# A hybrid decoder trunk: RWKV inverses on 64x64 tiles of TensorE, and another layout of the experts' tokens

**Trace summary.** How to read it: one execution, slowest core, us unless ns; L and a number is a source line. 1 busy time by engine, 2 the same in 40 slices (tenths; PEclk the granted TensorE clock), 3 DMA queues, 4 the chain that set the end, 5 groups by cost and what they waited for, 6 DMA issues and landing times.

```text
span 1710.2 us, 17610 instructions
## 1 busy us (share of the span) xinstructions
PE 1295.2 (76%) x7438; PEld 773.4 (45%) x7438; DVE 429.6 (25%) x1085; ACT 177.6 (10%) x419; POOL 29.0 (2%) x81
## 2 busy tenths in 40 slices
PE   7999979899899687666767766968677567666655
PEld 6888868789864333212313312844433133222311
DVE  1354685455422511001001001072510011011000
ACT  2233111011110100000000001141100000000000
POOL 4000010000000000000000000000000000000000
PEclk9999998889899888888988776988798888899997
DMA  6642310001026599999999998550299999999996
GB/s 146 188 146 75 122 50 1 1 1 50 1 99 249 213 409 409 409 409 409 409 409 409 409 409 314 194 197 1 99 400 409 409 409 409 409 409 409 409 409 266
DMA packets 152410, 452.62 MB, mean 265 GB/s; under 512 B 18269, under 2 KB 50183, under 8 KB 152327
## 3 DMA queue, kind: packets, MB, share of 16 engines
q1 hardware_dynamic: 152327, 451.44, 68.2%
HBM read 450.37 MB, written 1.05 MB: 264 GB/s over the span
## 4 chain that ended last, share of the span: by engine, by line
PE 44%; DMA 43%; DVE 7%; SPq 3%; DVEq 2%; issue 2%; ACT 1%; ACTq 0%
DMA arena<-in_moe_w_gate 20%; DMA arena<-in_moe_w_up 20%; PE ps L578 6%; PE ps L935 6%; PE ps L873 5%; PE ps L728 5%; PE ps L615 4%; PE ps L781 3%; DMA arena<-in_moe_w_down 3%; PE ps L795 3%; PE ps L791 2%; SPq L302 2%; PE ps L842 1%; SPq L380 1%; PE ps L815 1%
## 5 line engine op out<-in xcount | busy, mean ns | idle before, releaser
L935 PE MATMUL ps<-arena 128*32 128x512 f32 x2048 | 319.6, 759 | 233.4 <-DMA arena<-in_moe_w_gate 133.2
L935 PEld LDWEIGHTS ps<-arena 128*32 128x32 f32 x2048 | 64.2, 126 | 476.2 <-issue 170.8
L962 PE MATMUL ps<-arena 128*32 128x512 f32 x1024 | 136.9, 678 | 58.1 <-DMA arena<-in_moe_w_down 50.6
L1719 DVE TENSOR_TENSOR arena<-arena,ps 128x512 f32<-128x512 f32 x16 | 11.0, 687 | 548.2 <-PE ps L935 548.2
L873 PEld LDWEIGHTS ps<-arena 128*128 128x128 f32 x512 | 123.2, 335 | 31.2 <-issue 18.5
L873 PE MATMUL ps<-arena 128*128 128x128 f32 x512 | 126.2, 409 | 12.4 <-DVE arena L1664 12.4
L578 PE MATMUL ps<-arena 128*128 128x256 f32 x576 | 129.8, 389 | 2.7 <-DVE arena L1255 1.6
L578 PEld LDWEIGHTS ps<-arena 128*128 128x128 f32 x576 | 112.2, 196 | 19.8 <-DVE arena L1255 2.3
L962 PEld LDWEIGHTS ps<-arena 128*32 128x32 f32 x1024 | 35.6, 118 | 142.2 <-DMA arena<-in_moe_w_down 73.4
L615 PE MATMUL ps<-arena 128*128 128x256 f32 x416 | 93.0, 380 | 2.1 <-DVE arena L1312 1.4
L728 PE MATMUL ps<-arena 128*128 128x512 f32 x192 | 86.1, 609 | 0.5 <-DVE arena L1778 0.5
(11 more groups left out here) (328 smaller groups left out, 1118.2 us busy)
## 6 DMA issues: line engine op xcount, KB each, us to landing
arena<-in_moe_w_gate SPq DMA_DIRECT2D x64, 2048.0 KB, 23.9
arena<-in_moe_w_up SPq DMA_DIRECT2D x64, 2048.0 KB, 23.8
arena<-in_moe_w_down SPq DMA_DIRECT2D x64, 2048.0 KB, 23.8
arena<-in_e_w_in SPq DMA_DIRECT2D x25, 1024.0 KB, 5.5
arena<-in_e_w_out SPq DMA_DIRECT2D x4, 2048.0 KB, 7.7
arena<-in_o_w_in SPq DMA_DIRECT2D x6, 1024.0 KB, 12.7
arena<-in_o_w_out SPq DMA_DIRECT2D x2, 2048.0 KB, 9.9
h<-in_x SPq DMA_DIRECT2D x1, 1024.0 KB, 5.3
```

The costliest lines, as they stand in the source:

```text
L935: i = pe.matmul(ps[32 * q:32 * q + 32, 4 + kind, :], xg[:, 2 * j + kk2, q * SLOTS:(q + 1) * SLOTS], w_up[place][:, q, kk2, :], start=(j == ...
L962: i = pe.matmul(ps[32 * q:32 * q + 32, 6 + half, :], hidT[:, j, q * SLOTS:(q + 1) * SLOTS], w_down[place][:, q, half * BANK:(half + 1) * B ...
```

**Old kernel.**

- median of 3 runs: 1717.05 us (1713.39 to 1717.12)
- profiled execution, its own time: 1711.93 us
- its span: 1710.2 us
- TensorE busy: 1295.2 us (76%)
- VectorE busy: 429.6 us (25%)
- DMA, mean over the span: 265 GB/s
- RWKV rounds: about 252 to 492 us
- DMA, 340 to 420 us: 1 GB/s
- DMA, 580 to 590 us (first gather of layer 0): 0 GB/s
- DMA, 1227 to 1236 us (first gather of layer 1): 0 GB/s
- DMA, 620 to 1000 us and 1250 to 1600 us: 409 GB/s
- granted TensorE clock, 340 to 360 us: 1.00
- granted clock, 305 to 315 us (solve): 0.50
- `over_rms` on VectorE (L1248), two instructions of 128x1024: 1.42 us

**Reference program.**

```python
def wkv7_scan(r, w, k, v, a, bb):
    def step(s, inp):
        r_t, w_t, k_t, v_t, a_t, b_t = inp
        sa = jnp.einsum("bhvk,bhk->bhv", s, a_t)
        s = s * w_t[:, :, None, :] + sa[..., None] * b_t[:, :, None, :] + v_t[..., None] * k_t[:, :, None, :]
        return s, jnp.einsum("bhvk,bhk->bhv", s, r_t)
...
    def run_block(args):
        tok, e = args
        xb = x_pad[tok]
        hb = jax.nn.silu(xb @ w_gate[e]) * (xb @ w_up[e])
        return hb @ w_down[e]
```

**Modification.** The two diagonal 64x64 blocks of each 128x128 matrix are now stacked on the partitions (rows 0 to 63 and 64 to 127) and each is inverted with 64x64 matmuls, whose tile of the array is its own quarter; five levels reach blocks of 64. The off-diagonal part of the 128 block is made once, by two groups of half-size matmuls, and kept in a new tile XE; GpSimd and ScalarE fill it, and the solve reads XT for the upper and XE for the lower rows. The masks are cut to the same form (`halves`, 12 x 64 a partition), built by GpSimd at the start. Separately, `hf` is stored plane by plane, so that the gather's weights are contiguous; VectorE writes it with a strided read. Two pairs of semaphores are merged.

```diff
-                for n in range(6):
+                for n in range(5):
                     for w in range(2):
                         for m in range(4):
                             c, hh = m // 2, m % 2
-                            i = pe.matmul(ps[:, b0 + 1, m * P:(m + 1) * P], bar[w][:, hh, c, 0, :], X[w][:, m, :],
-                                          start=True, stop=True)
+                            for q in halfs:
+                                i = pe.matmul(ps[q, b0 + 1, m * HD:(m + 1) * HD], bar[w][q, hh, c, 0, q], X[w][q, m, :],
+                                              start=True, stop=True, skip_group_check=True)
                         i.then_inc(S(f"lx{w}"), 1)
...
-                        if n < 5:
-                            for m in range(4):
-                                i = pe.matmul(ps[:, b0 + 2, m * P:(m + 1) * P], XT[w][:, m, :], TX[w][:, m, :],
-                                              start=True, stop=True)
-                            i.then_inc(S(f"xlx{w}"), 1)
                         for m in range(4):
-                            i = pe.matmul(ps[:, b0 + 3, m * P:(m + 1) * P], TX[w][:, m, :], XT[w][:, m, :],
-                                          start=True, stop=True)
+                            for q in halfs:
+                                i = pe.matmul(ps[q, b0 + 2, m * HD:(m + 1) * HD], XT[w][q, m, :], TX[w][q, m, :],
+                                              start=True, stop=True, skip_group_check=True)
                         i.then_inc(S(f"xlx{w}"), 1)
+                        for m in range(4):
+                            for q in halfs:
+                                i = pe.matmul(ps[q, b0 + 3, m * HD:(m + 1) * HD], TX[w][q, m, :], XT[w][q, m, :],
+                                              start=True, stop=True, skip_group_check=True)
+                        i.then_inc(S(f"xlx{w}"), 1)
+                for w in range(2):
+                    for m in range(4):
+                        c, hh = m // 2, m % 2
+                        i = pe.matmul(ps[low, b0 + 1, m * HD:(m + 1) * HD], bar[w][top, hh, c, 0, low], X[w][top, m, :],
+                                      start=True, stop=True, skip_group_check=True)
+                    i.then_inc(S(f"lx{w}"), 1)
+                for w in range(2):
+                    pe.wait_ge(S(f"lx_taken{w}"), pair * 6 + 6)
+                    for m in range(4):
+                        i = pe.matmul(ps[top, b0 + 2, m * HD:(m + 1) * HD], TX[w][low, m, :], XT[w][low, m, :],
+                                      start=True, stop=True, skip_group_check=True)
+                    i.then_inc(S(f"xlx{w}"), 1)
...
+                        if c == 0:
+                            pe.wait_ge(S(f"xe_ready{w}"), 2 * pair + 2)
                         for hh in range(2):
-                            i = pe.matmul(ps[:, b0 + 2 + hh, 0:HD], XT[w][:, 2 * c + hh, :], rhs[w][:, hh, c, :],
-                                          start=True, stop=True)
+                            pe.matmul(ps[top, b0 + 2 + hh, 0:HD], XT[w][top, 2 * c + hh, :], rhs[w][top, hh, c, :],
+                                      start=True, stop=True, skip_group_check=True)
+                        for hh in range(2):
+                            i = pe.matmul(ps[low, b0 + 2 + hh, 0:HD], XE[w][:, 2 * c + hh, :], rhs[w][:, hh, c, :],
+                                          start=True, stop=True, skip_group_check=True)
...
                         i = pe.matmul(ps[:, bank, k * P:(k + 1) * P],
-                                      hf[:, t, :].rearrange("p (f k) -> p k f", k=KD)[:, 4 * part + k, :],
+                                      hf[:, t, (4 * part + k) * P:(4 * part + k + 1) * P],
                                       sel[:, t, :], start=(t == 0), stop=(t == NT - 1))
...
                 for t in range(NT):
-                    i = tsc(dst[:, t, :], h[:, t, :], rstd[:, t:t + 1], None, ALU.mult)
+                    to, of = dst[:, t, :], h[:, t, :]
+                    if planes:
+                        to, of = to.rearrange("p (k f) -> p k f", k=KD), of.rearrange("p (f k) -> p k f", k=KD)
+                    i = tsc(to, of, rstd[:, t:t + 1], None, ALU.mult)
```

More of the change, by code:

```diff
@@ L123, in trunk @@
         mask_ar = sb("mask_ar", [P, 2, P])
-        mask_level = sb("mask_level", [P, 6, P])
-        mask_level_t = sb("mask_level_t", [P, 6, P])
         mask_pair = sb("mask_pair", [P, P])
+        halves = sb("halves", [P, 12, HD])
         band = sb("band", [P, 2 * P])
@@ L156, in trunk @@
         agate = m0.take(KD, T)
+        mask_level = dec.rearrange("p k t -> p (k t)")[:, 0:6 * P].rearrange("p (n t) -> p n t", t=P)
+        mask_level_t = dec.rearrange("p k t -> p (k t)")[:, 6 * P:12 * P].rearrange("p (n t) -> p n t", t=P)
         e2 = [m0.take(NT, P) for _ in range(2)]
@@ L199, in trunk @@
         bar = [rb.take(2, NT, 2, P) for _ in range(2)]
-        X = [rb.take(NT * 2, P) for _ in range(2)]
-        XT = [rb.take(NT * 2, P) for _ in range(2)]
-        TX = [rb.take(NT * 2, P) for _ in range(2)]
+        X = [rb.take(NT * 2, HD) for _ in range(2)]
+        XE = [rb.take(NT * 2, HD) for _ in range(2)]
+        XT = [rb.take(NT * 2, HD) for _ in range(4)][0:2]
+        TX = [rb.take(NT * 2, HD) for _ in range(4)][0:2]
         vtok = [rb.take(NT, P) for _ in range(2)]
@@ L463, in _ @@
             for t, v in ((ones, 1.0), (head_sum, 0.0), (head_mean, 0.0), (group_mean, 1.0 / 256),
-                         (upper, 1.0), (upper_strict, 1.0), (mask_level, 0.0), (mask_level_t, 0.0),
+                         (upper, 1.0), (upper_strict, 1.0), (dec[:, 0:6, :], 0.0),
                          (mask_pair, 0.0), (mask_ar, 1.0),
@@ L526, in _ @@
             pool.drain()
+            for half in range(2):
+                q, f = slice(HD * half, HD * half + HD), slice(HD * half, HD * half + HD)
+                pool.tensor_copy(halves[q, 0:5, :], mask_level[q, 0:5, f])
+                pool.tensor_copy(halves[q, 5:10, :], mask_level_t[q, 0:5, f])
+                pool.tensor_copy(halves[q, 10, :], mask_pair[q, f])
+                pool.tensor_copy(halves[q, 11, :], ident[q, f])
+                pool.drain()
             for dup, half in ((dup_even, 0), (dup_odd, 1)):
@@ L543, in _ @@
                     pool.wait_ge(S(f"solved{w}"), pair + 1)
-                    pool.tensor_copy(XT[w], bc(ident[:].unsqueeze(1), 4, P)).then_inc(S(f"x_reset{w}"), 1)
+                    pool.tensor_copy(XT[w], bc(halves[:, 11:12, :], 4, HD)).then_inc(S(f"x_reset{w}"), 1)
+                pool.drain()
+                for w in range(2):
+                    pool.wait_ge(S(f"x_level{w}"), pair * 11 + 11)
+                    pool.tensor_copy(XE[w][HD:P], XT[w][HD:P]).then_inc(S(f"xe_ready{w}"), 1)
+                pool.drain()
         @block.tensor
@@ L588, in _ @@
             pe.transpose(ps[:, 7, 0:114], rows[0:114, 0, :], ident[0:114, 0:114])
-            pe.transpose(ps[:, 7, P:P + 56], rows[0:56, 1, :], ident[0:56, 0:56]).then_inc(S("par_turned"), 1)
+            pe.transpose(ps[:, 7, P:P + 56], rows[0:56, 1, :], ident[0:56, 0:56]).then_inc(S("par_dt_out"), 1)
             for t in range(NT):
@@ L593, in _ @@
                                   wdt[:, k, :], start=(k == 0), stop=(k == KD - 1))
-            i.then_inc(S("dt_ready"), 1)
+            i.then_inc(S("par_dt_out"), 1)
             pe.wait_ge(S("dt_abs"), 1)
@@ L731, in project_out @@
                 return i
+            top, low = slice(0, HD), slice(HD, P)
+            halfs = (top, low)
             for pair in range(KD // 2):
@@ L768, in _ @@
                     for m in range(4):
-                        i = pe.transpose(ps[:, b0, m * P:(m + 1) * P], XT[w][:, m, :], ident[:])
+                        for q in halfs:
+                            i = pe.matmul(ps[q, b0, m * HD:(m + 1) * HD], XT[w][q, m, :], ident[q, q], start=True,
+                                          stop=True, skip_group_check=True)
                     i.then_inc(S(f"x_turned{w}"), 1)
-                for n in range(6):
+                for n in range(5):
                     for w in range(2):
                         b0 = 4 * w
-                        pe.wait_ge(S(f"x_level{w}"), pair * 12 + max(2 * n, 1))
+                        pe.wait_ge(S(f"x_level{w}"), pair * 11 + max(2 * n, 1))
                         for m in range(4):
                             c, hh = m // 2, m % 2
-                            i = pe.matmul(ps[:, b0 + 1, m * P:(m + 1) * P], bar[w][:, hh, c, 0, :], X[w][:, m, :],
-                                          start=True, stop=True)
+                            for q in halfs:
+                                i = pe.matmul(ps[q, b0 + 1, m * HD:(m + 1) * HD], bar[w][q, hh, c, 0, q], X[w][q, m, :],
+                                              start=True, stop=True, skip_group_check=True)
                         i.then_inc(S(f"lx{w}"), 1)
@@ L786, in _ @@
```

(73 more changed lines are left out.)

**Outcome.** Change in run time: -3.2%.

| kernel | median | beside it, before | ratio, 95% interval |
|---|---|---|---|
| changed | 1658.83 us (4 runs) | 1715.22 us | 0.9684 [0.9642, 0.9726] |

What follows compares the result with a forecast made beforehand. TensorE alone was taken to set the RWKV levels, with almost no DMA to hide behind. From 1717 us, 30 for the levels, 3 for the first and last levels and 4 for the gather came off: 1680 us, range 1650 to 1718.

Steps and rivals of the forecast that it cites:

- That TensorE alone set the levels and no transfer hid them: RWKV rounds: 48 gapless matmul records of 112 ns make a level 5.4 us, 107 us in all, with almost no DMA.
- That the weight loads of two opposite quarters overlap: RWKV levels: records on the two opposite quarters overlap, as side-by-side tiles did, so 20 levels save 1.5 us each, 30 us.
- That without overlap a record would take some 65 ns and a level 6 us: RWKV levels: 96 half-width records run one after another are each bound by their weight load, some 65 ns, 6 us a level.
- The size of a record, 40 ns, and so of a level, 3.9 us: RWKV levels: with the quarters overlapping, about 40 ns a record and 3.9 us a level, 20 x 1.5 = 30 us saved.
- The rest of the rounds: RWKV rounds: the last level and the first, slow one give about 1 us a round, less the XE copies: 3 us.
- That VectorE comes near to being the limit: RWKV levels: VectorE's own work, about 3 us a level, comes near to being the limit once a level takes 3.9 us.
- The gather at 5 us gained and 1 lost: First gather of each layer: 7.93 us to 5 us, 5 us saved in two layers; strided VectorE work gives 1 us back.
- The way to the other side: RWKV levels: weight loads don't overlap, level 6 us, or clock held at half; kernel ends near 1725 us; slower given 0.13.

**Why the prediction was right, and what it sized wrong.**

The main cause of the 56 us is that a level of the RWKV inverse, which TensorE alone set, now runs its records on two opposite quarters of the array at the same time. In the second round 48 records of 112 ns, 5.36 us a level, became 96 records, 29 ns each within a group, and a level 3.0 us on average. With all records of the levels on one quarter, the first group of 32 records took 3.67 us instead of 1.97 at the same half clock, where the kernel before took 3.78 us for the same products in 16 records: the smaller matmuls by themselves bring almost nothing. The kernel with one quarter alone took 1813.59 us beside 1716.85 of before, as its clock also stayed at half through the levels.

- That TensorE alone set the levels and no transfer hid them: right. From 331.4 to 356.4 us of the kernel before it was busy for 25.00 of 25.00 us, and 50.7 of the 58 us between the two profiles lie in the four rounds.
- That the weight loads of two opposite quarters overlap: right. The rows of before had shown overlap only for tiles that shared all rows or all columns (64 and 131 ns). The Trainium skill's page TensorEngine Tiling (Array Packing), section Key Properties, says that different tiles can load weights and multiply in parallel; the trace agrees: at half clock the first group of a round takes 62 ns a record on two quarters and 115 on one, and the next group 53 and 107.
- That without overlap a record would take some 65 ns and a level 6 us: too long. On one quarter records started 50 to 60 ns apart at full clock, which makes a level about 5.1 us as an estimate.
- The size of a record, 40 ns, and so of a level, 3.9 us: this term was mis-sized the most. A record took 29 ns and a level 3.0 us. The sixteen levels at full clock, four a round, gave 2.35 us each, 38 us, where the prediction's 1.5 us a level gives 24.
- The rest of the rounds: too low as well. It had been put at 9 us, which is 1.5 us for each of the four first levels, at half clock, and 3 us net for the first and last ones beyond that. It gave 13 net. Over the four rounds of the profiles the first levels got 10.5 us shorter (7.22 to 5.23 us in the second round, 8.54 to 5.09 in the fourth, where the kernel before stayed longer at half clock), and the last level up to the solve 7.0 us (4.79 to 2.98 in the second). Against that, the work ahead of the levels took 3.1 us more and the solve 1.3.
- That VectorE comes near to being the limit: right for three of the four rounds. In the levels of the second round it is busy for 10.22 of 12.50 us, and with 80 more copies on it, 0.33 us each in the chain, the kernel took 1677.83 us, 18 us more by the ratios. In the fourth round, where VectorE has nothing to prepare, a level took 2.94 us with the copies as without. TensorE, busy for 12.24 of 12.50 us, is still the busier of the two.
- The gather at 5 us gained and 1 lost: right in kind. The 4 us net are within what was measured: the kernel before with the gather's part alone was 2.1 us faster (4.3 faster to 0.3 slower). The first gather of each layer fell from 7.93 to 5.51 and 5.91 us, and VectorE's strided pass ahead of it rose from 1.42 to 2.26 us, so 1.7 us in the two layers. The later gathers fell from 7.83 to 3.78 us each and gained next to nothing: behind them the chain waits for transfers of 24 us. On the stride, the Trainium skill's page SBUF — State Buffer (in Door 1: The DMA port swizzle) says that each access that crosses to a new line of 16 bytes pays; the gather's old step of 8 float32 is 32 bytes, and the trace agrees, with 245 ns a record strided and 118 contiguous.
- The way to the other side, weight loads that don't overlap or a clock held at half through the levels: neither came with both quarters at work, where the clock rose to 1.00 after the first level. With only one at work the clock did stay at 0.50.

The errors went the same way: the forecast of 1680 us was 21 us too high, 17 of them in the rounds (33 forecast, 50 measured with the gather's old layout put back in the changed kernel).

**What to carry to other kernels.**

Where a chain of small dependent matmuls keeps TensorE busy without a gap, it can pay to cut block-diagonal matrices so that opposite quarters of the array work in turns. Order the matmuls so that neighbours in the program lie on different tiles: the same matmuls in groups of four, eight records, on each quarter gave 12 us of the gain back. Price it by the overlapped pace, and then ask which engine comes next as the limit; here VectorE had little room left after a gain of 44% in a level. A matmul made twice as fast in a stage that waits for transfers gains only where the transfers stand still: 56 us less gather time came to about 2.

**What was not expected of the hardware.**

- With one 64x64 quarter at work and TensorE busy for 19.94 of 20.00 us, the granted clock stayed at 0.50 (1.2 GHz), for whole levels on end, and records took 107 ns. With two quarters in turns, TensorE was busy for 4.87 of 4.90 us of the first level at 0.50, and then the clock rose to 1.00 (2.4 GHz) and stayed there through the other four levels. So busy time alone doesn't tell which clock is granted; what does is not shown.
- With the matmuls grouped by quarter, the first record of a later group began on one quarter before the last three of the group ahead of it had started on the other (at 325.34 us against 325.40, 325.45 and 325.51). So matmuls on different tiles need not start in the order of the program.
- Two quarters in turns took 29 ns a record at full clock and 53 to 62 at half; one quarter took 107 to 115 at half.
